# A decoder layer with a mixture of experts: the output sums kept in PSUM, gated queries and a sigmoid reordered, idle products added

### Which function is being tuned?

```python
h = concat([meta, x])                       # 16 meta + 256 tokens, 1024 channels
proj = rmsnorm(h, norm1_gain) @ w_in        # u, q, fpre, v, og, gates
y_s5 = s5_mixer(u, ...)                     # complex diagonal scan, gelu, gated by y @ w_glu
y_hg = hgrn2_mixer(q, fpre, v, og, ...)     # silu(q), decays exp(cumsum(log f)), rmsnorm, silu(og)
merged = sigmoid(g1) * (y_s5 @ w_branch_s5) + sigmoid(g2) * (y_hg @ w_branch_hgrn)
h = h + merged @ w_out
# experts: each token picks 4 of 32
gu = xb @ w_gate_up[e] + b_gate_up[e]
gate, up = min(gu[:, ::2], 7), clip(gu[:, 1::2], -7, 7)
h = h + sum_e weight * (((up + 1) * gate * sigmoid(1.702 * gate)) @ w_down[e] + b_down[e])
return rmsnorm(h, final_norm_gain)[:, 16:]
```

### What does the change do?

The four banks of the sums become two tensors of 1024 columns, and every item accumulates into them: the first item starts the sums, four products with the identity add x, and VectorE's add_item is gone, as is its last sum. The final square reads PSUM, the scaling and the store go by halves. VectorE multiplies the queries by their sigmoid ahead of the decay scans; ScalarE's sigmoid of the output gate comes after the first decay exponential, a projection ahead of the turning of kh. ScalarE lays a quarter of the turned second token tile. Idle products (keep_warm) go from 2 and 1 to 3 and 2, and seven more come before the first projection. In the last round two items, not one, load their pieces alone. What ranks the further items moves from the first item into the second and third.

```diff
-        ps = [ctx.enter_context(nc.psum_tensor(f"ps{i}", [P, 512], F32)) for i in range(8)]
+        banks = [ctx.enter_context(nc.psum_tensor(f"ps{2 * i}", [P, 1024], F32)) for i in range(4)]
+        ps = [banks[i // 2][:, 512 * (i % 2):512 * (i % 2) + 512] for i in range(8)]
...
+        LAST_ALONE = ALONE - UP - PIECES
...
-                    if not in_pair(r) or (last and r >= ALONE - UP):
+                    if not in_pair(r) or (last and r >= LAST_ALONE):
...
+            act.wait_ge(s["gain1_ready"], 1)
+            act.wait_ge(s["turned_x"], 2)
+            for k in range(4, KD):
+                last = f(xnT[:, k, META + P:META + 2 * P], ps[3][:, (k - 4) * P:(k - 3) * P], ACT.Identity, scale=gain1[:, k:k + 1])
+            last.then_inc(s["xnT_ready"], 1)
...
             f(sg, qT, ACT.Sigmoid).then_inc(s["q_sig"], 1)
-            f(osg, ogT[:, :, :], ACT.Sigmoid).then_inc(s["og_sig"], 1)
             f(bT, kT, ACT.Ln).then_inc(s["logf"], 1)
...
             next_proj(2)
+            f(osg, ogT[:, :, :], ACT.Sigmoid).then_inc(s["og_sig"], 1)
             act.wait_ge(s["gelu_in"], 1)
...
-            act.wait_ge(s["added1"], n_items + 1)
             for t in range(TT):
-                act.wait_ge(s["last_sum"], t + 1)
-                link(f(squares, x[:, t, :], ACT.Square, accum_out=small[:, 40 + t:41 + t]))
+                act.wait_ge(s[("comb0", "comb1")[t]], n_items + 1)
+                link(f(squares, banks[3 - t][:, :], ACT.Square, accum_out=small[:, 40 + t:41 + t]))
...
-                keep_warm(2 - t, 7)
+                keep_warm(3 - t, 7)
...
             last.then_inc(s["s5rows_turned"], 1)
+            keep_warm(7, 7)
...
-            pe.wait_ge(s["xnT_ready"], 1)
+            pe.wait_ge(s["xnT_ready"], 2)
...
             last.then_inc(s["diag_mm"], 1)
+            project()
             pe.wait_ge(s["kh_ready"], 1)
             pe.wait_ge(s["gelu_in"], 1)
...
             level(0)
-            project()
...
-            def add_last(w):
+            def add_last(w, first=False):
+
 
                 pe.wait_ge(s["ct_ready"], w + 1)
                 pe.wait_ge(s["ysl_ready"], w + 1)
-                pe.wait_ge(s["added1"], w + 1)
                 for t, sm in ((0, "comb0"), (1, "comb1")):
                     for b in range(2):
                         hs = slice(SLOTS * b, SLOTS * (b + 1))
-                        last = mm(ps[(6, 4)[t] + b][:, :], ctr[hs, t * P:(t + 1) * P], ysl[hs, :], True, True)
+                        last = mm(ps[(6, 4)[t] + b][:, :], ctr[hs, t * P:(t + 1) * P], ysl[hs, :], first, True)
                     last.then_inc(s[sm], 1)
...
+            def add_tokens(t, b):
+
+                mm(ps[(6, 4)[t] + b][:, :], ident, x[:, t, 512 * b:512 * b + 512], False, True)
...
+                    if q is None and i == 1 and m >= HEAD + ROUND - 4:
+                        add_tokens((m - 3) // 2, (m - 3) % 2)
+                    if m == 1 and i == 0:
+                        first_of_further()
+                    if m == 1 and i == 2:
                         slots_in_rows()
-                    if m == 0 and i == 2:
+                    if q is None and m == 2 and i == 0:
                         further_items()
                 if m == 0:
                     turn_last(1)
...
             lay_turned(1, 0)
-            lay_turned(1, 1)
...
+            dve.wait_ge(s["q_sig"], 1)
+            tt(qT, qT, sg, MU).then_inc(s["kq_ready"], 1)
             dve.wait_ge(s["ones_set"], 1)
             dve.wait_ge(s["logf"], 1)
...
             y_sq = mark(tt(yt, y5, y5, MU))
-            dve.wait_ge(s["q_sig"], 1)
-            tt(qT, qT, sg, MU).then_inc(s["kq_ready"], 1)
...
-                add_item(w)
...
-            for t in range(TT):
-                dve.wait_ge(s[("comb0", "comb1")[t]], n_items + 1)
-                for b in range(2):
-                    last = tt(x[:, t, 512 * b:512 * b + 512], ps[(6, 4)[t] + b][:, :], x[:, t, 512 * b:512 * b + 512], AD)
-                last.then_inc(s["last_sum"], 1)
-            dve.wait_ge(s["last_sum"], TT)
             dve.wait_ge(s["lastgain"], 16)
             for t in range(TT):
                 dve.wait_ge(s["root_out"], 6 + t)
                 link(V.reciprocal(small[:, 42 + t:43 + t], small[:, 40 + t:41 + t]))
-                stt(x2[:, t, :], x[:, t, :], small[:, 42 + t:43 + t], fgain, MU, MU).then_inc(s["w_last"], 1)
+                for b in range(2):
+                    hs = slice(512 * b, 512 * b + 512)
+                    stt(x2[:, t, hs], ps[(6, 4)[t] + b], small[:, 42 + t:43 + t], fgain[:, hs], MU, MU).then_inc(s["w_last"], 1)
 
 
 # ---- launch: one core; inputs and outputs as the reference has them ----
```

More of the change, by code:

```diff
@@ L265, in build @@
                     pick_ready gathered xg_ready gate_in gate_sg h_done
-                    ct_mm ct_ready ysl_ready comb0 comb1 added1 piece_used w_last xgs_ready xg_turned
-                    grow_in down_bias last_sum
+                    ct_mm ct_ready ysl_ready comb0 comb1 piece_used w_last xgs_ready xg_turned
+                    grow_in down_bias
                     acol dch ach w_gate w_up ohb_ready h_turned hT_ready w_pickw var_in root_out""".split():
@@ L320, in landing @@
                 return q * (16 * ROUND * PIECES // PLACES) + turns
-            if in_pair(r) and not (last and r >= ALONE - UP):
+            if in_pair(r) and not (last and r >= LAST_ALONE):
                 return None
             once_more = 16 * (ALONE // PLACES) + 16
-            return once_more if in_pair(r) else q * 16 + once_more
+            if r % PLACES != 1:
+                return once_more
+            return q * 16 + once_more + (16 if last and r > LAST_ALONE + PLACES else 0)
         block = ctx.enter_context(nc.Block())
@@ L409, in _ @@
             for t in range(TT):
-                sp.wait_ge(s["w_last"], t + 1)
-                sp.dma_start(out.rearrange("b (t p) d -> p (b t) d", p=P)[:, t, :], x2[:, t, :]).then_inc(s["out_stored"], 16)
-            sp.wait_ge(s["out_stored"], 16 * TT)
+                for b in range(2):
+                    hs = slice(512 * b, 512 * b + 512)
+                    sp.wait_ge(s["w_last"], 2 * t + b + 1)
+                    sp.dma_start(out.rearrange("b (t p) d -> p (b t) d", p=P)[:, t, hs], x2[:, t, hs]).then_inc(s["out_stored"], 16)
+            sp.wait_ge(s["out_stored"], 16 * 2 * TT)
         @block.gpsimd
@@ L634, in _ @@
             lay_gathered(0, 6)
-            act.wait_ge(s["count_ready"], 1)
-            n_items = act.value_load(idx[0:1, ITEMS:ITEMS + 1], min_val=E, max_val=ITEMS)
             def combine_parts(w):
@@ L643, in _, with one_item @@
             combine_parts(0)
-            last_item = act.value_load(idx[0:1, ITEMS + 1:ITEMS + 2], min_val=E - 1, max_val=ITEMS - 1)
-            with act.Fori(0, last_item) as w:
+            def one_item(w):
                 act.wait_ge(s["gate_in"], w + 1)
@@ L651, in _ @@
                 f(ysl, ps[2][:, :], ACT.Copy).then_inc(s["ysl_ready"], 1)
+            one_item(0)
+            one_item(1)
+            act.wait_ge(s["count_ready"], 1)
+            n_items = act.value_load(idx[0:1, ITEMS:ITEMS + 1], min_val=E, max_val=ITEMS)
+            last_item = act.value_load(idx[0:1, ITEMS + 1:ITEMS + 2], min_val=E - 1, max_val=ITEMS - 1)
+            with act.Fori(2, last_item) as w:
+                one_item(w)
             act.wait_ge(s["gate_in"], n_items)
@@ L959, in _, with first_of_further @@
             add_bias(1).then_inc(s["ohb_used"], 1)
+            def first_of_further():
+                pe.wait_ge(s["cnt_ready"], 1)
+                pe.wait_ge(s["ysl_ready"], 2)
+                mm(ps[2][0:E, 0:1], tri[0:E, 0:E], cx, True, True)
+                mm(ps[2][0:1, 1:2], ones[0:E, 0:1], cx, True, True).then_inc(s["start_mm"], 1)
             def slots_in_rows():
                 pe.wait_ge(s["slot_ready"], 1)
+                pe.wait_ge(s["count_ready"], 1)
                 for t in range(TT):
-                    tr(ps[7][0:E, t * P:(t + 1) * P], slot[t])
-                    last = tr(ps[7][0:E, (2 + t) * P:(3 + t) * P], wt[t])
+                    tr(ps[2][0:E, t * P:(t + 1) * P], slot[t])
+                    last = tr(ps[2][0:E, (2 + t) * P:(3 + t) * P], wt[t])
                 last.then_inc(s["tr_mm"], 1)
-                pe.wait_ge(s["cnt_ready"], 1)
-                mm(ps[3][0:E, 1:2], tri[0:E, 0:E], cx, True, True)
-                mm(ps[3][0:1, 2:3], ones[0:E, 0:1], cx, True, True).then_inc(s["start_mm"], 1)
             def further_items():
                 pe.wait_ge(s["oh_ready"], 1)
+                pe.wait_ge(s["ysl_ready"], 3)
                 further = oh[:, E:ITEMS]
                 for t in range(TT):
-                    o = ps[6][:, P * t:P * (t + 1)]
+                    o = ps[2][:, P * t:P * (t + 1)]
                     mm(o[:, 0:EXTRA], slT[:, t * P:(t + 1) * P], further, True, False)
@@ L978, in further_items @@
```

(48 more changed lines are left out.)

### What did one profiled run look like?

The page is one execution under the profiler, slowest core; times in us unless marked ns, Lnnn a source line. Parts: engine busy times, 40 slices in busy tenths (PEclk is TensorE's granted clock), DMA queues, the critical chain, the costliest instruction groups (busy, mean ns, idle before and its releaser), DMA issues.

```text
span 1177.2 us, 13757 instructions
## 1 busy us (share of the span) xinstructions
PE 1144.6 (97%) x5459; PEld 495.7 (42%) x5459; DVE 443.1 (38%) x1101; ACT 178.7 (15%) x326; POOL 7.7 (1%) x19
## 2 busy tenths in 40 slices
PE   9999999999999999999999999999999999999996
PEld 7857798663333333333333333333333333333332
DVE  5989885333222222332333222222222222222224
ACT  5444733020000000000000000000000000000001
POOL 2000000000000000000000000000000000000000
PEclk9999999999999999999999999999999999999999
DMA  7554206969999999999999999999999999999994
GB/s 229 188 212 183 107 1 263 326 273 394 424 427 427 427 436 429 433 430 433 430 429 430 434 433 430 431 433 433 429 431 431 434 434 425 432 434 430 431 423 169
DMA packets 47205, 436.42 MB, mean 371 GB/s; under 512 B 17326, under 2 KB 19566, under 8 KB 31296
## 3 DMA queue, kind: packets, MB, share of 16 engines
q1 hardware_dynamic: 46464, 435.16, 88.2%
q0 software_dynamic: 448, 0.64, 0.2%
q10 hardware_dynamic: 256, 0.09, 0.0%
HBM read 434.27 MB, written 1.05 MB: 370 GB/s over the span
## 4 chain that ended last, share of the span: by engine, by line
PE 76%; DMA 20%; DVE 2%; ACT 1%; issue 0%; SPq 0%; DVEq 0%; ACTq 0%
PE ps L669 72%; DMA ring<-in_w_gate_up 16%; PE ps L672 4%; DMA mixed<-in_w_gate_up 3%; DVE ring L1096 1%; DMA x<-in_x 0%; ACT ring L444 0%; DVE mixed L1102 0%; DVE ring L1272 0%; DVE ring L1099 0%; DVE ring L1102 0%; DVE x L1096 0%; ACT mixed L444 0%; DVE mixed L1096 0%; ACT L444 0%
## 5 line engine op out<-in xcount | busy, mean ns | idle before, releaser
L669 PE MATMUL ps<-ring,mixed 128*64 128x512 f32 (+1 forms) x2560 | 570.1, 588 | 13.8 <-DMA ring<-in_w_gate_up 11.5
L669 PEld LDWEIGHTS ps<-ring,mixed 128*64 128x64 f32 (+1 forms) x2560 | 187.4, 139 | 356.2 <-issue 327.9
L1099 DVE TENSOR_SCALAR mixed<-ps 128x256 f32<-128x256 f32 x128 | 45.4, 418 | 585.3 <-PE ps L669 585.3
L669 PE MATMUL ps<-ring 128*128 128x256 f32 (+7 forms) x936 | 190.8, 394 | 3.4 <-DVE ring L1096 3.4
L669 PEld LDWEIGHTS ps<-ring 128*128 128x128 f32 (+2 forms) x936 | 143.4, 186 | 47.9 <-issue 25.3
L669 PE MATMUL ps<-mixed,cst 128*64 128x512 f32 (+2 forms) x776 | 161.3, 611 | 1.5 <-issue 1.3
L669 PE MATMUL ps<-mixed 128*64 128x512 f32 (+2 forms) x704 | 154.0, 561 | 2.4 <-DMA mixed<-in_w_gate_up 2.3
L444 ACT ACTIVATE mixed<-mixed 128x512 f32<-128x512 f32 (+1 forms) x36 | 24.0, 676 | 484.7 <-DVE mixed L1099 484.7
L669 PEld LDWEIGHTS ps<-mixed 128*64 128x64 f32 (+1 forms) x704 | 57.8, 144 | 87.5 <-issue 80.3
L669 PEld LDWEIGHTS ps<-mixed,cst 128*64 128x64 f32 (+2 forms) x776 | 45.1, 151 | 111.2 <-issue 110.1
L1096 DVE TENSOR_TENSOR x<-ps,x 128x512 f32<-128x512 f32 (+1 forms) x137 | 84.6, 677 | 13.8 <-PE ps L669 13.8
(11 more groups left out here) (150 smaller groups left out, 276.9 us busy)
## 6 DMA issues: line engine op xcount, KB each, us to landing
ring<-in_w_gate_up SPq DMA_DIRECT2D x38, 4096.0 KB, 37.5
ring<-in_w_down SPq DMA_DIRECT2D x15, 4096.0 KB, 36.9
ring<-in_w_gate_up SPq DMA_DIRECT2D x28, 2048.0 KB, 16.2
ring<-in_w_down SPq DMA_DIRECT2D x20, 2048.0 KB, 22.3
mixed<-in_w_gate_up SPq DMA_DIRECT2D x10, 4096.0 KB, 36.1
mixed<-in_w_down SPq DMA_DIRECT2D x5, 4096.0 KB, 39.7
ring<-in_w_in SPq DMA_DIRECT2D x8, 2048.0 KB, 8.5
mixed<-in_w_down SPq DMA_DIRECT2D x4, 2048.0 KB, 16.6
```

Of the source, the lines that this page charges most:

```text
L669: return nc.tensor.matmul(o, l, r, start=start, stop=stop, skip_group_check=True)
L1099: return V.tensor_scalar(o, i, s1, s2, op0, op1) if op1 is not None else V.tensor_scalar(o, i, s1, None, op0)
```

### What were the times without the change?

| what | value |
|---|---|
| median of 3 runs | 1179.24 us (1179.0 to 1181.82) |
| profiled execution, and its span | 1179.03 us, 1177.2 us |
| busy share of TensorE, VectorE, ScalarE | 97%, 38%, 15% |
| mean granted clock of TensorE | 0.996 of full speed |
| HBM read | 434.27 MB, 370 GB/s over the span |
| HBM in slices 7 to 10 of 40 (each 29.4 us) | 263, 326, 273, 394 GB/s |
| HBM in slices 11 to 39 | 423 to 436 GB/s |
| longest shares of the chain that ended last | products 72%, gate and up transfers 16% + 3% |

### What happened to the run time?

New time over old: 0.9942, so faster.

The changed kernel takes 1172.86 us (median of 6 runs, 1171.38 to 1173.66) where the kernel before takes 1179.05 us (6 runs, 1177.82 to 1181.82). The ratio is 0.9942 with a 95% interval of 0.9932 to 0.9952, so it is 0.5 to 0.7% faster: 6.2 us between the medians, 6.8 us by the ratio. Its profiled execution took 1173.35 us, with a span of 1171.5 us against 1177.2 us.

A forecast was written before the change was run, and what follows sets the result against it. The prediction took the expert loop to be bound by its weight transfers, so their start and what follows the last item count. Its terms, 1.1 + 2.2 + 1.3 + 0.7 = 5.3 us, gave 1173.9 us, range 1168.5 to 1178.5 us.

The forecast's parts named there:

- The stream of weights sets the pace: Expert loop: transfers run at 423 to 436 GB/s, about 29.1 us an item against TensorE's 27.76 us; the stream's beginning counts.
- VectorE's additions: Expert loop: the additions taken out of every item cost nothing there, so removing them gains nothing in the loop.
- The start, 1.1 us by a faster first projection: Before the first projection: one copy fewer on VectorE, and idle products keep TensorE going; 1.1 us off.
- The decay scans, 2.2 us: Around the decay scans: one sigmoid and the queries' multiplication move, a projection fills TensorE's idle time; about 2.2 us gained.
- TensorE is then busy up to the experts: From the projection moved ahead of the diagonal products, TensorE works on up to the experts, so about 2.2 us come through.
- The products with the identity are swallowed by the waits for weights: Expert loop: the four added products with the identity cost nothing, being hidden by the waits for weights.
- The end, 1.3 us: After the last item: ScalarE's square no longer waits 1.35 us for additions, the store by halves ends earlier; 1.3 us gained.
- Finer pieces in the last two items, 0.7 us: Last two items: finer pieces of weights let TensorE start a little sooner, an estimated 0.7 us gained.

### Why was the prediction right, and which of its steps were not?

The prediction was 1173.9 us in a range of 1168.5 to 1178.5 us, and the time is 1172.86 us. Its main step stands, and some of its terms do not.

**The stream of weights sets the pace: right, and its earlier start is the main cause of the gain.** The prediction held that the expert loop goes at the pace of its transfers, so that work taken out of the loop is worth nothing and what counts is when the transfers begin and what follows them. With the change the expert weights are read at 416 to 435 GB/s in all slices of 29 us from the tenth to the last but one, and TensorE has time in hand once the stream runs. With about 9 us of further products in the expert loop the kernel took 1173.68 us, 0.6 us more by the ratios and within the noise. TensorE's reserve there is not much larger: with these products its idle time between 300 and 1140 us fell from 8.7 to 1.5 us. VectorE's additions, which the change takes out of every item, cost nothing in the loop: in the trace before, TensorE waited for VectorE there only once, for 0.8 us, as it does after the change, and for gate and up weights 13.8 us. What the change gains, it gains by starting the stream earlier and by ending sooner after it. With all that lies ahead of the experts put back, the kernel took 1175.39 us; by the ratios to the kernel before (0.9965 and 0.9942) 2.7 us of about 6.8 us were lost again, with 1.9 us of uncertainty; it is the largest part that was measured. The first expert load is asked for at 189.69 us before the change, at 188.67 us with the old front put back, and at 185.84 to 187.78 us in the seven profiled executions with the new front. A later start is passed on whole: 188.67 in place of 185.84 us put the turning of the last item (the transposition ahead of its down product) at 1155.45 in place of 1151.61 us.

The DMA page of the Trainium skill ("DMA: Bandwidth & Descriptors", section "Where 436 GB/s comes from") puts the limit of HBM at about 358 GB/s a core and that of the fabric at 435 GB/s, and says that the first binds for transfers from HBM; a note just above that section has 358 GB/s only for two cores that stream at once. Here one core ran alone, and its reads went at 416 to 435 GB/s: the traces do not agree with 358 GB/s as the limit, and come close to the second figure.

**The start, 1.1 us by a faster first projection: the size was about right, by luck, the reason was not shown.** The first projection of the kernel before ran at a granted clock of 0.50 of full speed, 1.2 GHz, between 14.0 and 16.5 us and took 5.62 us. I put that down to its idle time and expected idle products to cure it. Without the seven idle products the kernel took 1172.43 us, with them 1172.86 us (2.3 us of uncertainty), and the projection took 3.93 us against 3.83 us. With the whole front of before, an idle stretch of 1.08 us ahead of it included, it took 3.94 us in another profiled execution, at full clock. So the projection was slow in one of two executions with the old front, and how often that happens is open. What remains is that VectorE's work on the S5 scan starts at 26.63 us without the seven products and 26.91 us with them, against 27.76 us with the old front: 0.9 to 1.1 us, which the shorter way to the first projection gives without any slow clock.

**The decay scans, 2.2 us: right where the clock stays up; that TensorE is then busy up to the experts was wrong.** The prediction moved one sigmoid and one multiplication out of VectorE's way and a projection into TensorE's idle time, and took TensorE to be busy from there on. From VectorE's first work on the S5 scan to the first expert load it took 161.3 us before the change (160.9 us with the whole front of before put back into the changed kernel) and 158.9 us in the changed kernel. But the change leaves TensorE 1.53 us idle ahead of the product with w_glu (the GLU product), where it had no wait before. In three of seven profiled executions that have the new order this product took 3.69 us (granted clock 1.00, 2.4 GHz), in the other four 5.38 us (0.67 to 0.68 on average, so partly at 1.2 GHz), and there the stretch was 160.4 us. So the reordering is worth 2.0 to 2.3 us or 0.5 to 0.9 us, by the clock that is granted after that gap. The clock page of the Trainium skill ("TensorE: Matmul & The Clock Gate", "Part 1: The HAM clock gate") says that the same kernel can show different numbers of slow products at its start from run to run; the traces agree in kind, with 3.69 and 5.38 us for one product in the middle of a kernel.

**The products with the identity are swallowed by the waits for weights: wrong, by the traces.** The prediction counted the four products that add x to the sums at nothing. Each takes 1.12 us, and all four lie in the fourth to seventh item, where the transfers still follow closely behind TensorE's progress. They delay the release of places (the buffers into which weights are loaded), and in one stretch of 10 us the transfers fall to 382 GB/s, where the kernel before had 434. Without these products (x is then not added) that stretch has 426 GB/s, and from the first expert load to the last item's turning it took 964.2 us, against 965.8 to 966.8 us in three executions with them. The kernel took 1171.07 us, 1.7 us less by the ratios, which by itself is within the noise of 2.3 us. The same kind of work later in the loop is free, as the 9 us above show. The step that failed is that slack was taken as an average over the loop; early on the traces show none.

**The first item was missed.** The change moves the ranking of the further items out of the first item, whose gate and up products then take 13.95 us in place of about 16.5 us; the prediction gave that no price. Before, the transfers fell to 338 and 392 GB/s in two stretches of 10 us there, and with the change they stay at 424 and 429 GB/s. That this matters is shown by 5.9 us of idle products in the first item: 1179.83 us, 7 us slower. But the filled hole does not come through in full. With the ranking put back the kernel took 1174.57 us, 1.4 us more by the ratios, which the noise does not clear, and the stretch from the first load to the last item's turning was 966.2 us, no longer than without; the later hole was then nearly closed (424 in place of 382 GB/s), so that the two holes stand in for each other in part is read from the windows and not tested apart. Both changes together left 965.8 to 966.8 us in that stretch, where one execution of the kernel before had 967.5 us.

**The end, 1.3 us: right in kind, a little small.** From the end of the last down product to the end it took 10.8 us before (1177.2 - 1166.38) and takes 9.07 us now (9.06 to 9.15 us in all eight executions with the new end), 1.75 us less, since the square reads PSUM without waiting for sums and the scaling and the store go by halves.

**Finer pieces in the last two items, 0.7 us: not resolved.** The prediction gave no working for this term, and no run shows it. With one item loaded alone, as before, the kernel took 1173.97 us, 1.1 us more by the ratios with 2.3 us of uncertainty, and by the trace its last item was turned only 0.3 us later, counted from the first load.

The terms as measured, 2.7 us for the front, 1.75 us for the end and 0.7 to 1.7 us for the stream, make 5.2 to 6.2 us, against 6.2 us between the medians and 6.8 us by the ratio, with 1.2 us of uncertainty either way. In the one pair of traces the last down product, partly at half the clock, takes 1.6 us away again and the front shows 3.85 us. That the forecast of 5.3 us came so close is luck in part: the price of the identity products and the gain in the first item, both left out of it, work against each other, and the 0.7 us for finer pieces, which no run shows, fills the place of the 0.7 to 1.7 us that the stream gained.

### What carries over to other kernels?

In a kernel that streams weights from HBM, first count from the moment at which the first load is asked for: what moved that moment here was paid in full, 9 us of work in the loop behind a full set of places cost nothing that could be measured (and nearly used up the reserve), and what lies in the first items, before the transfers are the slower side, was paid, 7 us for 5.9 us, because it frees places late. So look at the transfers' rate in short stretches rather than over the whole loop, and put work that has to be done once into the middle of it, as far as the engine's idle time there reaches. And read the granted clock beside a slow product before calling its length a property of the kernel: one profiled execution can show a product at half speed that another shows at full speed.

### What did the runs show of the hardware that was not expected?

After short idle times the granted clock of TensorE fell in some executions and not in others, with the same instructions. The GLU product after 1.53 us of idle time took 3.69 us in three executions and 5.38 us in four; the first projection after 1.08 us took 5.62 us in one and 3.94 us in another. The last item's down product, after idle times of 1.06 and 0.86 us, took 3.65 us in the one execution before the change and 5.26 to 5.35 us in seven of the eight executions profiled with at least the new end. It was also slow where only one item loads its pieces alone, so the cause of that stays open. A float32 product of 128 rows by 512 columns with a stationary tile of 128 by 128 (two instructions) took 1.12 us, some two and a half times the 0.46 us at which the products of the experts, with stationary tiles of 128 by 64, follow each other (eight of them, 16 instructions, in 3.65 us).
